# The next tile's routing, the marks and the gathered dots of an expert layer interleaved over 76 units

**Profiler page.** The page is one execution under the profiler, slowest core; times in us unless marked ns, Lnnn a source line. Parts: engine busy times, 40 slices in busy tenths (PEclk is TensorE's granted clock), DMA queues, the critical chain, the costliest instruction groups (busy, mean ns, idle before and its releaser), DMA issues.

```text
span 1705.9 us, 24150 instructions
## 1 busy us (share of the span) xinstructions
PE 1651.9 (97%) x9013; PEld 1449.1 (85%) x9013; DVE 1251.1 (73%) x2462; ACT 691.9 (41%) x1030; POOL 831.9 (49%) x492
## 2 busy tenths in 40 slices
PE   9999999999999998899989989999999999999997
PEld 7778777788899998899989988999888888888886
DVE  3586894421255795999999999535888888888886
ACT  4545545422324344343443434333433333333332
POOL 6332233344633676776876677785524223332312
PEclk9999999999999999999999999999999999999999
DMA  5121122242422566997899689997999999999952
GB/s 203 63 75 62 50 75 74 87 148 87 161 74 71 177 208 236 343 379 233 291 379 364 222 290 367 375 372 284 394 401 354 375 382 358 375 376 353 385 200 86
DMA packets 126499, 417.61 MB, mean 245 GB/s; under 512 B 12976, under 2 KB 32432, under 8 KB 124848
## 3 DMA queue, kind: packets, MB, share of 16 engines
q1 hardware_dynamic: 70320, 232.81, 38.2%
q0 software_dynamic: 36864, 134.23, 21.0%
q10 hardware_dynamic: 19200, 49.03, 7.5%
HBM read 364.91 MB, written 50.86 MB: 244 GB/s over the span
## 4 chain that ended last, share of the span: by engine, by line
PE 76%; DVE 12%; DMA 5%; POOL 3%; issue 2%; ACT 2%; ACTq 0%; SPq 0%; DVEq 0%; POOLq 0%
PE ps L1362 14%; PE ps L1364 13%; PE ps L1363 13%; PE ps L1622 10%; PE ps L1621 10%; PE ps L1624 10%; DMA u_got<-u_rows,eid 4%; DVE right L1256 3%; DVE u_got L1126 2%; POOL w_lo L503 1%; PE ps L1474 1%; PE ps L1426 1%; POOL w_lo L459 1%; DMA raw<-w_units 1%; PE ps L1733 1%
## 5 line engine op out<-in xcount | busy, mean ns | idle before, releaser
L1362 PE MATMUL ps<-tok_hi,w_hi 128*128 128x384 f32 (+1 forms) x1472 | 531.1, 361 | 1.5 <-issue 1.5
L1364 PE MATMUL ps<-tok_hi,w_lo 128*128 128x384 f32 (+1 forms) x1472 | 521.7, 354 | 0.0
L1363 PE MATMUL ps<-tok_lo,w_hi 128*128 128x384 f32 (+1 forms) x1472 | 521.6, 354 | 0.0
L560 ACT ACTIVATE w_hi<-raw 128x1024 fp32r<-128x1024 f32 x330 | 349.2, 1059 | 391.0 <-PE ps L1624 288.4
L503 POOL TENSOR_TENSOR w_lo<-raw,w_hi 128x1024 fp32r<-128x1024 f32 x128 | 322.7, 2523 | 113.7 <-ACT w_hi L560 112.4
L459 POOL TENSOR_TENSOR w_lo<-raw,w_hi 128x1024 fp32r<-128x1024 f32 x76 | 182.2, 2401 | 315.0 <-ACT w_hi L560 314.9
L1362 PEld LDWEIGHTS ps<-tok_hi,w_hi 128*128 128x128 f32 x1472 | 280.4, 190 | 32.0 <-issue 12.3
L520 POOL DMA_INDIRECT v_got<-v_rows,eid x128 | 153.9, 1203 | 300.1 <-DVE own L1138 281.7
L1621 PE MATMUL ps<-w_hi,gh_hi 128*128 128x512 f32 x760 | 295.7, 389 | 0.0
L1622 PE MATMUL ps<-w_lo,gh_hi 128*128 128x512 f32 x760 | 295.7, 389 | 0.0
L1364 PEld LDWEIGHTS ps<-tok_hi,w_lo 128*128 128x128 f32 x1472 | 279.8, 190 | 18.1
(11 more groups left out here) (247 smaller groups left out, 1806.2 us busy)
## 6 DMA issues: line engine op xcount, KB each, us to landing
raw<-u_units SPq DMA_DIRECT2D x128, 512.0 KB, 4.7
raw<-v_rows SPq DMA_DIRECT2D x128, 512.0 KB, 6.7
raw<-w_units SPq DMA_DIRECT2D x78, 512.0 KB, 3.4
gate_d<-stage ACTq DMA_DIRECT2D x12, 2048.0 KB, 10.6
gelu_d<-gelu_t ACTq DMA_DIRECT2D x120, 192.0 KB, 4.7
gelu_in<-gelu_d SPq DMA_DIRECT2D x30, 768.0 KB, 8.1
gate_in<-gate_d SPq DMA_DIRECT2D x28, 768.0 KB, 12.5
gate_in<-gate_d SPq DMA_DIRECT2D x2, 1536.0 KB, 17.0
```

Source lines behind the costliest of these rows:

```text
L560: act.activation(hi_of(n), raw[:, n % RAW, :], ACT.Copy).then_inc(hi_done, 1)
L1362: pe.matmul(out_, l_hi, r_hi, start=start, stop=False)
L1363: pe.matmul(out_, l_hi, r_lo, start=False, stop=False)
L1364: return pe.matmul(out_, l_lo, r_hi, start=False, stop=stop)
```

**Timings so far.**

| | us |
|---|---|
| three timed runs | 1714.51, 1716.66, 1722.57 |
| median of them | 1716.66 |
| the profiled execution | 1707.7 |
| its span in the profile | 1705.9 |

**Reference program.**

```python
q = (xt @ wq).reshape(t_len, 8, 2, 64)
sub = einsum('thpd,hpkd->thpk', q, subkeys)          # 8 heads, 2 halves, 128 keys each
s_top, i_top = top_k(sub, 16)
cand = s_top[:, :, 0, :, None] + s_top[:, :, 1, None, :]
sc, ci = top_k(cand.reshape(t_len, 8, 256), 16)
eid = i1 * 128 + i2                                  # i1, i2: the keys behind ci
gate = softmax(sc)                                   # over a head's 16 picks
h = gelu(einsum('cd,ced->ce', xc, u[eid]))           # 128 picks of each token
out = einsum('ce,ced->cd', gate * h, v[eid])
```

**Patch.**

- The units of the three markings are 30 to 56, 62 to 88 and 94 to 115 (27, 27 and 22 units for 16 groups each, spread evenly: some units have a group's products behind them and some have none). Between them lie 5 units, 57 to 61 and 89 to 93. `TAIL` is 116.
- `route(1)` stays alone, ahead of unit 30. `route(2)` and `route(3)` run in the marking before them: after each half pass `route` calls `between`, which does the marks and dots of the next one or two units (15 steps for 27 units). What needs PSUM (from L1193 on) comes after the last mark, with two dots inside.
- The dots go by `DOT_PACE`: 3 up to unit 29, 30 over units 30 to 56, 2 over 57 to 61, 30 over 62 to 88, 2 over 89 to 93, 42 over 94 to 115, 19 over 116 to 125.
- Pool's loop is now: `rows_to(dots_by(k-1) + 5)`; in a marking unit wait until the marks of all groups up to unit k are made (`right_set`); `expert_lo(k)`.
- ScalarE reads the gates of the groups behind a unit after it; the last group of a marking after the first unit of the five that follow. `gate_exp(2)` and `gate_exp(3)` follow the second of the five.
- The first load of gates for the value stage is issued behind unit 123's weights instead of 120's; the second stays behind 124's. Two small buffers move in SBUF.

```diff
+FIRST_UNITS = 16
+STEPS = 15
+ROUTE_AT = {1: FIRST_UNITS, 2: 57, 3: 89}
+MARK_AT = {1: 30, 2: 62, 3: 94}
+MARK_UNITS = {1: 27, 2: 27, 3: 22}
+TAIL = MARK_AT[3] + MARK_UNITS[3]
+DOT_PACE = ((FIRST_UNITS + 6, 0), (MARK_AT[1], 3), (ROUTE_AT[2], 33), (MARK_AT[2], 35), (ROUTE_AT[3], 65),
+            (MARK_AT[3], 67), (TAIL, 109), (P - 2, P))
...
+    for (k0, n0), (k1, n1) in zip(DOT_PACE, DOT_PACE[1:]):
+        if k < k1:
+            return n0 + (n1 - n0) * max(0, k + 1 - k0) // (k1 - k0)
+    return P
+
+def groups_by(b, k):
+    return P // MARKED * (b - 1) + P // MARKED * k // MARK_UNITS[b]
+
+def groups_in(b, k):
+    return range(groups_by(b, k), groups_by(b, k + 1))
...
-                if j == P - 8:
+                if j == P - 5:
                     sp.wait_ge(gate_read, N_QUAD)
...
             for k in range(FIRST_UNITS, P):
+                b = marking_at(k)
+                rows_to(dots_by(k - 1) + U_SLOTS if k >= MARK_AT[1] else 3)
+                if b:
+                    pool.wait_ge(right_set, max(1, groups_by(b, k - MARK_AT[b] + 1)))
                 expert_lo(k)
-                rows_to(dots_by(k - 1) + U_SLOTS if k >= FIRST_UNITS + ROUTE_UNITS else 3)
...
+                for j in range(ROUTE_AT[b], MARK_AT[b]):
+                    expert_unit(j)
+                    if j == ROUTE_AT[b] and b > 1:
+                        for m in groups_in(b - 1, MARK_UNITS[b - 1] - 1):
+                            take_group(m)
+                    if j == (MARK_AT[b] - 3 if b == 1 else ROUTE_AT[b] + 1):
                         gate_exp(b)
...
                 for h, p in halves:
+                    if (h, p) == (EH // 2, 0):
+                        between()
                     ins = dve.max(s_top[:, h, p, 0:8], work[:, h, p, :])
                 settled(ins)
+                between()
...
                 settled(ins)
+                marks_end()
+                if b > 1:
+                    dve.wait_ge(gate_full, 32 * (b - 1))
                 pos = c_pos[:].rearrange("p h k -> p (h k)")
                 dve.tensor_scalar(c_line[:], pos, 3, None, ALU.logical_shift_right)
...
+            def mark_units_to(b, n):
+                while marked[0] < n:
+                    for m in groups_in(b, marked[0]):
+                        mark(m)
+                    dots_to(dots_by(MARK_AT[b] + marked[0]))
+                    marked[0] += 1
+
+            def next_marks(b):
+                asked[0] += 1
+                mark_units_to(b, MARK_UNITS[b] * asked[0] // STEPS)
+
+            route(1, dots_here=lambda: dots_to(dots_by(MARK_AT[1] - 1)))
             for b in range(1, NT):
-                parts = iter([dots_before(b - 1) + ROUTE_DOTS[b - 1] * i // 3 for i in (1, 2, 3)])
-                route(b, lambda: dots_to(next(parts)))
                 spread_picks(b)
-                for k in range(MARK_UNITS):
-                    mark(P // MARKED * (b - 1) + k)
-                    dots_to(dots_by(routed_at(b) + ROUTE_UNITS + k))
+                marked[0], asked[0] = 0, 0
+                if b + 1 < NT:
+                    route(b + 1, lambda: next_marks(b), lambda: mark_units_to(b, MARK_UNITS[b]),
+                          lambda: dots_to(dots_by(MARK_AT[b + 1] - 1)))
+                else:
+                    mark_units_to(b, MARK_UNITS[b])
```

More of the change, by code:

```diff
@@ L77, with marking_at @@
 GATE_GROUP, GELU_GROUP = 16, 4
[L80 to L87, removed]
 def dots_by(k):
[L92 to L99, removed]
+    for (k0, n0), (k1, n1) in zip(DOT_PACE, DOT_PACE[1:]):
[6 more added lines that the diff above has]
+    return range(groups_by(b, k), groups_by(b, k + 1))
+def marking_at(k):
+    for b in MARK_AT:
+        if MARK_AT[b] <= k < MARK_AT[b] + MARK_UNITS[b]:
+            return b
+    return 0
 HEADS = [("C", h) for h in range(NH)] + [("D", h) for h in range(NH)] + \
@@ L256, in peer_block @@
     left = at("left", R + 16, [P, 3, MARKED // 2, P, 2], F16)
-    right = [at(f"right{i}", R + kb, [P, 3, MARKED // 2, P, 2], F16) for i, kb in enumerate((22, 2))]
+    right = [at(f"right{i}", R + kb, [P, 3, MARKED // 2, P, 2], F16) for i, kb in enumerate((22, 2.5))]
     gelu_t = at("gelu_t", R + 32, [P, 2, DT])
@@ L784, in _, with take_group @@
                     gate_exp(0)
+            def take_group(m):
+                take_gates(2 * m)
+                take_gates(2 * m + 1)
             for b in range(1, NT):
[L786 to L791, removed]
-                        gate_exp(b)
-                for k in range(MARK_UNITS):
[L794 to L798, removed]
+                for j in range(ROUTE_AT[b], MARK_AT[b]):
[4 more added lines that the diff above has]
+                    if j == (MARK_AT[b] - 3 if b == 1 else ROUTE_AT[b] + 1):
+                        gate_exp(b)
+                for k in range(MARK_UNITS[b]):
+                    for m in groups_in(b, k - 1) if k > 0 else ():
+                        take_group(m)
+                    expert_unit(MARK_AT[b] + k)
             def finish_norm(t):
@@ L814, in _ @@
                 if j == TAIL:
-                    take_gates(N_QUAD - 2)
-                    take_gates(N_QUAD - 1)
+                    for m in groups_in(3, MARK_UNITS[3] - 1):
+                        take_group(m)
                 if j >= P - 3:
@@ L1139, in fma, with route @@
                                              ALU.mult, ALU.add).then_inc(fma_done, 1)
-            def route(b, dots_here=lambda: None):
+            def route(b, between=lambda: None, marks_end=lambda: None, dots_here=lambda: None):
                 halves = [(h, p) for h in range(EH) for p in range(2)]
@@ L1171, in route @@
                                           ALU.add))
-                dots_here()
+                between()
                 rows = cand[:].rearrange("p h a c -> p h (a c)")
```

34 lines of the change are left out of this document (21 added, 13 removed).

**Effect.** Run time went down by 1.2%.

The changed kernel takes **1699.66 us** (median of 4 runs, 1696.44 to 1701.65), the kernel before 1719.26 in the same series: a ratio of 0.9883, 95% interval 0.9859 to 0.9908. It is faster by 1.2%, 16 to 24 us by that interval. Its profiled execution took 1700.22 us, with a span of 1698.5.

A forecast was written before the change was run, and what follows sets the result against it. TensorE, busy 97%, bounds the kernel and loses 52.7 us waiting, mostly for the marks' products; 4 + 14 + 2 + 16 = 36 remain, a gain of 16.7 off the median 1716.66: 1700 us, range 1679 to 1718.

The forecast's parts named there:

- the room on VectorE in the first two markings: First two markings: VectorE's work fills 127 of 128 us at today's holds, with 19 us to spare under Pool's new order.
- The base: Expert stage of the kernel before: TensorE loses 52.7 us against its floor, the most the change can give.
- First and second marking: TensorE's remaining loss in units 30 to 56 and 62 to 88: 4 us in the first, 2 in the second.
- The turns: Turns of tiles 2 and 3: TensorE waits 5.2 us, plus 1.9 for the clock; 7 each, 14 for two.
- the hold of the second look-up: In each turn, Pool holds VectorE's second look-up, adding 2.4 us (4.75 against 2.30).
- Third marking and tail: From unit 94, transfers of 63.3 MB need 15 us more than TensorE; with 1 for gate loads, 16 us lost.
- The rate of 376: GB/s that the old kernel's loaded stretch moved over 80 us, taken for the transfers from unit 94 to 127.
- The gate loads: Two loads near the tail's end, issued one unit apart ahead of two units' weights: 1 us of loss.
- Pool's wait at nothing: Pool's wait for marks before the low half in marking units: no cost beyond the first marking's 4 us.
- the transfers keep up: Rival, from unit 94: transfers reach 415 GB/s whenever asked, the 16 us fall away; gain 31, 1686 us; chance 0.30.
- Pool's order does nothing: Rival: low halves still fall beside marks; first two markings lose some 10 us each, not 6 together; 1714 us; chance 0.15.
- the ring of five buffers sets the pace: Rival: gather buffers limit the last 61 dots to 195 us where TensorE has 153; 1726 us; chance 0.10.

The follow-up runs named there:

- Pool's part alone: Kernel before with only Pool's two edits, gathers issued first and a wait for the unit's marks before the low half; units, dots, routing unchanged: 1682.57 us, ratio 0.9801.

**Why the prediction came out right, and where it did not.**

The forecast was 1700, the median is 1699.66. The mechanisms that carried most of the number were right, the room on VectorE in the first two markings above all, but that it came so close is luck: what remains lost was put at 36 us and measured 44.8, the loss to start from at 52.7 and measured 62.3, and the two errors cancelled.

- **The base.** The sum started from 52.7 us lost. A second execution lost 62.3 (the first was 10 us better, in the first marking alone). The prediction took its gain off the median, and so counted a lucky execution's loss against usual times; it had not asked where the 9 us between its execution and the median lay. Between like executions the gain is 62.3 - 44.8 = 17.5, against 16.7 in the sum.
- **First and second marking**, 4 and 2: measured 3.9 and 1.9. The first came about much as foretold, with the stop of 1.4 us for unit 32's low half in the waits above; the second is only the clock behind the turn, which the sum had in the turns.
- **The turns**, 7 each: measured 8.0, with 1.9 and 2.5 more for the slow unit behind them (the latter from unit 94: 6.7 us instead of 4.16), together 20.4 and not 14. The step that failed is the hold of the second look-up, taken as one low half (2.4): it was two (4.75). The text had this case as its upper end, 9 each. What it did not see is why there are two: Pool waits for the dot in the turn while ScalarE goes on, so the halves pile up. The two dots were put down at their own 2.3 us; taking them out gained 13 us in the two turns.
- **Third marking and tail**, 16: measured 9.9 + 13.1 = 23.0, or 20.5 without the clock of unit 94. The bytes were right (63.3 MB foretold; 353 GB/s x 121.59 us + 350 x 59.06 = 63.6). The rate of 376 was right only for the middle: from 1040 to 1150 the stretches moved 375 and 393 GB/s at shares of 0.98 and 1.03, but 325 in the 54 us before and 241 in the last 17. As only five gathers and four weights are held ahead, what is needed late cannot be moved early; so, it may be argued, a mean over the whole stretch was the wrong measure. The gate loads, which got 1 us beyond their bytes, lie in the worst place: the stop of 10.5 us is there. The path was not the foretold one either. TensorE was to wait for low halves held back by late dots; in the third marking it waited for `right` (2.1 and 3.6 us), whose mark stood on VectorE behind a dot that waited for its rows:

```profile
1087.01 1.22 DVE L1140 CUSTOM_DVE_ANT_0 u_got<-u_got,ps 128x1024 f32<-128x1024 f32 x1 [6.36 <-DMA u_got<-u_rows,eid]
```

- **Pool's wait at nothing, and VectorE "just keeps up without any gain from Pool's new order".** The second was said of the first two markings, and there it is nearly so: with Pool's loop of before they lose 7.8 and 2.5. For the third the prediction counted marks that nothing holds (2.5 each) and so leant on the wait without giving it a price: with Pool's loop of before it loses 23.4 against 9.9. And the price of the two edits apart was not seen at all: the gathers ahead of the low half cost 43 us without the wait (1709.9 to 1752.7), and the wait gives 53 back. The sentence that nothing hangs on the wait but the low half and the next gathers named the right queue, but not that the gathers' place sets where the low half falls on VectorE.
- **The rivals.** That the transfers keep up (1686) is out: the third marking and the tail lose 23.0, though the DMA engines moved 375 to 393 GB/s at shares of 0.98 to 1.03 there. That Pool's order does nothing (1714) is out by 10 us, less than its sum says. That the ring of five buffers sets the pace (1726) is out: 45 dots in the 121.6 us of the third marking and unit 116 are 2.7 a dot, under its 3.05.
- **What was not asked.** Pool's part alone is worth 33 us, and moving routing and dots costs 17 of them as built (1682.6 to 1699.7): the stage sums show 9 in the turns, 12 in the tail, and 5 gained in the markings. The first version of the plan that beats the old plan with Pool's part is the one with even dots and none in the turns (1677.66 against 1682.57, with ratios whose intervals overlap).

**What to carry to other kernels.**

Where two engines hold each other up, ask what starts the holding instruction: here a freed buffer started Pool, and so its half fell on the same product in every round. Place such work by a signal behind the instruction it would hold, and issue ahead of that wait everything that others need from the same queue; each of the two alone made this kernel slower. A few small steps left inside a chain that ends in a wait of TensorE cost what they set off on other engines, not their own time, and work moved to the end of a stage has to be weighed against the transfers of that end and not against the stage's mean.

**What the runs showed of the hardware.**

- Two edits to Pool's queue, which alone made the kernel 0.9% and 2.5% slower, made it 2.0% faster together.
- The dot has a mean of 1.21 to 1.22 us in all kernels, whatever lies beside it, while a product goes from 0.69 to 1.89 and a look-up from 2.30 to 7.09; for single instructions the excess is about the length of the low halves beside them (3.85 - 1.29 = 2.56 beside one of 2.40; 7.09 - 2.30 = 4.79 beside two of 4.75). In both the held instruction's record starts first, by 0.30 and 0.18 us.
- Two loads of 1.5 MB issued on ScalarE's queue took 11.83 us to issue while the transfers were full, and ScalarE's next rounding began after 10.63 idle us.
- The mixture of weights, gathers and gates ran at 375 to 393 GB/s over stretches of 40 to 70 us with all DMA engines busy.
- After a stop of 7.5 us the next unit had a granted clock of 0.66, a mixture of 1.2 and 2.4 GHz, and took 6.10 us instead of 4.16; with the turns' stops cut to 2.7 and 1.7 us, the second and third marking lost 1.1 and 0.1 in all.
